# Query projections placed among the key and value projections, compressed scores one stage later, three weight splits from GpSimd to VectorE

**Profile.** One profiled execution on the slowest core, in us unless ns is written; L12 is line 12 of the kernel. 1 busy time (PEld: TensorE's weight loads), 2 busy tenths in 40 slices (PEclk: granted clock), 3 DMA queues, 4 the chain that ended last, 5 costly groups with the idle time before them and its releaser, 6 DMA issues.

```text
span 848.5 us, 10097 instructions; the slowest of 8 cores (842.3 to 848.5 us)
## 1 busy us (share of the span) xinstructions
PE 788.6 (93%) x4172; PEld 473.9 (56%) x4172; DVE 340.8 (40%) x556; ACT 270.2 (32%) x390; POOL 87.1 (10%) x42
## 2 busy tenths in 40 slices
PE   8999999999999999998999999798999999968585
PEld 5788888877788888876863223232434444312121
DVE  5644275336223455579732010400135628641200
ACT  5514285237323567675612030110200210141010
POOL 0000000002433223424300020000200000000000
PEclk9999999999999999999999989999999999989899
DMA  8935378229421122242169999999999999999996
GB/s 258 315 125 173 100 241 279 100 92 291 163 69 57 49 75 75 76 124 75 51 241 325 345 332 339 331 342 339 344 309 320 349 343 353 310 338 339 348 333 237
DMA packets 37285, 197.36 MB, mean 233 GB/s; under 512 B 3956, under 2 KB 6388, under 8 KB 20340
## 3 DMA queue, kind: packets, MB, share of 16 engines
q1 hardware_dynamic: 37240, 196.72, 69.3%
HBM read 196.18 MB, written 0.52 MB: 232 GB/s over the span
## 4 chain that ended last, share of the span: by engine, by line
PE 77%; DMA 10%; DVE 7%; ACT 4%; issue 2%; SPq 1%; ACTq 0%; DVEq 0%
PE G L569 69%; DMA w_more<-wall_in 6%; DMA w_raw<-wall_in 4%; PE pv L569 3%; PE turn_scores L705 2%; PE turn_scores L569 1%; PE side L569 1%; DVE conv L1607 1%; DVE products L1605 1%; SPq L497 1%; ACT w_parts L897 1%; DVE w_parts L1190 1%; ACT L984 0%; PE side L794 0%; DVE kpT L1376 0%
## 5 line engine op out<-in xcount | busy, mean ns | idle before, releaser
L569 PE MATMUL G<-x_hi,w_parts 128*128 128x512 f32 x512 | 165.3, 398 | 3.4 <-DVE x_lo L1195 2.3
L569 PE MATMUL G<-w_parts,x_hi 128*128 128x512 f32 x512 | 163.2, 400 | 5.5 <-ACT f_sg L985 3.1
L897 ACT ACTIVATE w_parts<-w_raw 128x1024 fp32r<-128x1024 f32 x96 | 100.3, 1054 | 78.3 <-PE G L569 61.5
L550 POOL TENSOR_TENSOR w_parts<-w_raw,w_parts 128x1024 fp32r<-128x1024 f32 x32 | 77.0, 2412 | 346.4 <-ACT w_parts L897 346.4
L569 PEld LDWEIGHTS G<-w_parts,x_hi 128*128 128x128 f32 x512 | 95.5, 190 | 29.4 <-issue 3.5
L569 PEld LDWEIGHTS G<-x_hi,w_parts 128*128 128x128 f32 x512 | 96.9, 189 | 26.1 <-issue 4.3
L1190 DVE TENSOR_TENSOR w_parts<-w_raw,w_parts 128x1024 fp32r<-128x1024 f32 x64 | 77.2, 1223 | 71.3 <-ACT w_parts L897 70.3
L569 PE MATMUL G<-w_parts,x_lo 128*128 128x512 f32 x256 | 100.8, 394 | 0.0
L569 PE MATMUL G<-x_lo,w_parts 128*128 128x512 f32 x256 | 100.3, 392 | 0.0
L569 PE MATMUL G<-w_more,a_whole 128*128 128x512 f32 (+1 forms) x224 | 82.8, 594 | 0.0
L569 PE MATMUL G<-w_raw,a_whole 128*128 128x512 f32 (+1 forms) x160 | 60.6, 607 | 1.3 <-ACT a_whole L1081 1.3
(11 more groups left out here) (278 smaller groups left out, 747.6 us busy)
## 6 DMA issues: line engine op xcount, KB each, us to landing
w_more<-wall_in SPq DMA_DIRECT2D x75, 1024.0 KB, 11.8
w_raw<-wall_in SPq DMA_DIRECT2D x57, 1024.0 KB, 11.1
w_raw<-wall_in SPq DMA_DIRECT2D x96, 512.0 KB, 5.5
x_raw_a<-xT_in SPq DMA_DIRECT2D x4, 512.0 KB, 9.9
x_raw_b<-xT_in SPq DMA_DIRECT2D x4, 512.0 KB, 14.3
xq<-xT_in SPq DMA_DIRECT2D x1, 1024.0 KB, 7.7
XQ<-xq_in SPq DMA_DIRECT2D x1, 768.0 KB, 11.9
par<-par_in SPq DMA_DIRECT2D x1, 686.5 KB, 17.6
```

Of the source, the lines that this page charges most:

```text
L550: pool.tensor_tensor(w_at(w_lo, i % SPLIT, 0, W_COLS), w_at(w_raw, i % RAW, 0, W_COLS), w_at(w_hi, i % SPLIT, 0, W_COLS).bitcast(F), ALU.s ...
L569: return pe.matmul(o, l, r, start=start, stop=stop)
L897: f(w_at(w_hi, i % SPLIT, 0, W_COLS), w_at(w_raw, i % RAW, 0, W_COLS), ACT.Copy).then_inc(S("w_hi"), 1)
```

**Old kernel.**

| what | us |
|---|---|
| time, median of 3 runs (lowest to highest) | 852.33 (849.81 to 852.7) |
| time of the profiled execution | 850.28 |
| its span on the slowest core, core 6 | 848.5 |
| spans of the 8 cores | 842.3 to 848.5 |
| TensorE busy of the span | 788.6 |
| VectorE, ScalarE, GpSimd busy | 340.8, 270.2, 87.1 |

**Computes.**

```
nq, kc, vc, ks, vs, kw, vw, ng, nz, hq, hf, hi, hz = split(x @ w_in)
kc, vc = compress(kc), compress(vc)          # gelu(blocks @ w1) @ w2
s   = q @ kc - slopes * distance             # compressed scores
p_c = masked_softmax(s);  o_c = p_c @ vc
o_s, o_w = attention on ks, vs and on kw, vw
a   = gate0 * o_c + gate1 * o_s + gate2 * o_w
hq  = silu(hq);  o = hgrn2(hq, k, log f, hi)
y   = concat(a * silu(nz), o * silu(hz)) @ w_out
```

**Modification.** The two nq pieces are no longer pieces of their own in the order: their 16 steps follow the six steps of ks1, kw0 and kw1, three, three, two, three, three, two at a time, and the eight steps of hq0 follow one by one the eight steps of vsw (`QUERIES_BEHIND`). hq0 gets a bank of its own, that of `pv`, which the compressed scores use later; hq1 now takes bank 3. The compression's small matmuls stand among vsw's steps, the gates behind hq0's fourth step, and the compressed scores behind hi0's first step in place of vsw's third. The low parts of hi0's first three steps are VectorE's. Four small buffers move, and the host lays `wall` out by the new list. What is computed is the same, matmul for matmul.

```diff
-    + [(n, "keys") for n in ("ks1", "kw0", "kw1")] + [("w1v", "w1"), ("nq0", "tokens"), ("nq1", "tokens")]
-    + [("vsw", "values"), ("hq0", "tokens"), ("hq1", "tokens"), ("hi0", "values")]
+    + [(n, "keys") for n in ("ks1", "kw0", "kw1")] + [("w1v", "w1")]
+    + [("vsw", "values"), ("hq1", "tokens"), ("hi0", "values")]
...
+QUERIES_BEHIND = {("ks1", 0): ("nq0", 3), ("ks1", 1): ("nq0", 3), ("kw0", 0): ("nq0", 2),
+                  ("kw0", 1): ("nq1", 3), ("kw1", 0): ("nq1", 3), ("kw1", 1): ("nq1", 2)}
+QUERIES_BEHIND |= {("vsw", part): ("hq0", 1) for part in range(8)}
...
-        work += [(name, kind, part) for part in range(KINDS[kind])]
-        last[name] = len(work) - 1
+        queries = []
+        for part in range(KINDS[kind]):
+            work.append((name, kind, part))
+            last[name] = len(work) - 1
+            other, n = QUERIES_BEHIND.get((name, part), (None, 0))
+            if n and other not in first:
+                first[other] = len(work)
+                queries.append(other)
+            for _ in range(n):
+                work.append((other, "tokens", len([w for w in work if w[0] == other])))
+                last[other] = len(work) - 1
...
-            turn = 0
+            turn = NT - 1 if name == "vsw" else 0
...
+        for other in queries:
+
+            b = NT if other == "hq0" else turn % NT
+            banks[other], before[other, 0], user[b] = (b,), user[b], (other, 0)
+            turn += b < NT
...
-ON_POOL = [FIRST["hi0"] <= i < FIRST["zs"] for i in range(STEPS)]
+ON_POOL = [FIRST["hi0"] + LEAD <= i < FIRST["zs"] for i in range(STEPS)]
...
-FOLD_AT = FIRST["nq0"] + 2
+FOLD_AT = LAST["w1v"] + 3
 GELU_AT, CMP_AT, CMP_TAKE_AT = FOLD_AT + 1, FOLD_AT + 3, FOLD_AT + 4
-GATES_AT = FIRST["vsw"]
-CMP_SCORES_AT = GATES_AT + 2
+GATES_AT = CMP_TAKE_AT + 1
+CMP_SCORES_AT = FIRST["hi0"]
...
                 if t == CMP_SCORES_AT:
                     pe.wait_ge(S("q_ready"), 2)
+                    pe.wait_ge(S("hq_staged"), 1)
```

More of the change, by code:

```diff
@@ L334, in build @@
         hidden = [at(a_at + 4096 + 1024 * n, f"hidden{n}", 2 * P) for n in range(2)]
[L335 to L338, removed]
+        gel_k = at(a_at + 6144, "gel_k", HALF)
+        gel_v = at(a_at + 6400, "gel_v", GROUPS * P)
+        w2_sb = at(a_at + 7424, "w2_sb", 2 * P)
+        fold = at(a_at + 8448, "fold", HALF)
         msk_f = at(a_at + 12288, "msk_f", MASKS)
@@ L1712 @@
     wa, wb, wz = np.split(np.asarray(od_w_in)[0], 3, axis=1)
-    ab = np.stack([row_steps(wb).reshape(NB, 8, P, W_COLS), row_steps(wa).reshape(NB, 8, P, W_COLS)], axis=1).reshape(-1, P, W_COLS)
-    z = own_steps(wz)
-    ab = np.concatenate([ab[0:16], z[0:8], ab[16:32], z[8:16], ab[32:64], z[16:32]])
     ple, gate = np.asarray(ple_w), np.asarray(ple_gate_w)
@@ L1718 @@
     z_steps = zs.reshape(KC, P, 2, W_COLS).transpose(0, 2, 1, 3).reshape(2 * KC, P, W_COLS)
-    wall = np.concatenate([
-        key_steps(w["kc"])[[0, 2, 1, 3]], key_steps(w["vc"]), key_steps(w["ks"])[:2], w1_steps(ev_cmp_w1_k), key_steps(w["ks"])[2:],
-        key_steps(w["kw"]), w1_steps(ev_cmp_w1_v), row_steps(w["nq"]), row_steps(np.concatenate([w["vs"], w["vw"]], axis=1)),
-        row_steps(w["hq"]), row_steps(w["hi"])[:8], key_steps(w["hf"]), row_steps(w["hi"])[8:], z_steps,
-        packed_steps(np.asarray(ev_w_out)[0]), packed_steps(ple[0]), packed_steps(gate[0]),
-        ab, own_steps(ple[1]), own_steps(np.asarray(od_w_out)[0]), own_steps(gate[1])])
+    keys = {n: key_steps(w[n]) for n in ("kc", "vc", "ks", "kw", "hf")}
+    steps = {f"{n}{j}": v[2 * j:2 * j + 2] for n, v in keys.items() for j in range(len(v) // 2)}
+    steps |= {"w1k": w1_steps(ev_cmp_w1_k), "w1v": w1_steps(ev_cmp_w1_v)}
+    rows = {"nq": w["nq"], "hq": w["hq"], "hi": w["hi"], "b": wb, "a": wa}
+    for n, v in rows.items():
+        each = row_steps(v)
+        steps |= {f"{n}{j}": each[8 * j:8 * j + 8] for j in range(len(each) // 8)}
+    steps |= {"vsw": row_steps(np.concatenate([w["vs"], w["vw"]], axis=1)), "zs": z_steps, "out0": packed_steps(np.asarray(ev_w_out)[0]),
+              "ple0": packed_steps(ple[0]), "gate0": packed_steps(gate[0])}
+    pairs = {"z": wz, "ple1_": ple[1], "out1_": np.asarray(od_w_out)[0], "gate1_": gate[1]}
+    for n, v in pairs.items():
+        each = own_steps(v)
+        steps |= {f"{n}{j}": each[len(each) // 2 * j:len(each) // 2 * (j + 1)] for j in range(PAIRS)}
+    wall = np.stack([steps[name][part] for name, _, part in WORK])
     def doubled(steps):
```

**Forecast.** TensorE was taken to bound up to zs, transfers after. Savings of 0.09 + 0.63 + 1.11 + 0.24 + 1.76 = 3.8 us, from 852.33, gave 848.5 us, range 845.4 to 851.6.

**Outcome.** Change in run time: -0.51%.

| what | before | changed |
|---|---|---|
| time, median, us | 851.9 (849.81 to 852.78) | 846.96 (846.14 to 848.97) |
| ratio, 95% interval | | 0.9949 [0.9933, 0.9966] |
| time of the profiled execution | 850.28 | 847.05 |
| its span, and that of all cores | 848.5 (842.3 to 848.5) | 845.3 (843.2 to 845.3) |
| TensorE busy of the span | 788.6 | 786.0 |

What follows compares the result with a forecast made beforehand.

Steps and rivals of the forecast that it cites:

- What bounds the kernel: From first key step to zs TensorE bounds, with four pauses around hq0, hq1 and hi0; from zs on, transfers.
- The four pauses of the earlier trace rows: Core 6: hq0's first matmul 0.93 us, its transpose 1.11, hi0's first matmul 0.24, hi0's second bank 1.76.
- nq among the key steps: Spreading nq's query steps among key steps saves at most its window's idle time on core 6, 0.09 us.
- vsw to the queries: The 0.93 us pause behind vsw shrinks to hq1's 0.3 us wait for VectorE's second copy; saved 0.63 us.
- hq0's transposes: The wait for VectorE's product behind the sigmoid goes, saving 1.11 us, but with nothing to spare.
- hi0's first step: Waits for GpSimd's low part (0.24 us) and for hq1's bank (1.76 us) both go.
- Compressed scores: Behind hi0's first step, VectorE's chain may slow beside GpSimd; taken as 0, ends 0 and 1.4 us.
- The gates: Half-clock stretch behind the 32 narrow matmuls, costing 1.7 us, left as is; ends -1.7 and +1.7 us.
- the first rival: Clock behind the gates stays up, as nq1's transposes no longer follow directly: 1.7 us more, 846.8 us; chance 0.18.
- the second: After zs, where all cores draw weights, half of the lead is given back: 850.4 us; chance 0.20.
- The third: Splits fail to supply short steps in w1v and hq1: ten steps, 10.1 us more, 858.6 us; chance 0.07.
- The sum and the median: Savings before zs total 3.8 us, kept to the end; median forecast 848.5 us, 0.45% less; chance 0.55.

Runs made afterwards that it cites:

- the run with nq alone a step earlier: Against the kernel before: only nq's steps spread, with folds, compressed blocks and gates one step earlier than in the nq-only variant; ratio 0.9974 [0.9958, 0.9989].
- The run with nq alone: Against the kernel before: only nq's steps spread, folds, gates and compressed scores placed as in the changed kernel, hq0 its own piece; ratio 0.9965 [0.9951, 0.9979].
- the run with other banks: The kernel before with hq0 in the third bank and hq1 in the fourth; ratio to before 0.9988 [0.9972, 1.0005].
- the run with GpSimd: The changed kernel with the low parts of hi0's first three steps on GpSimd again; ratio to before 0.9959 [0.9945, 0.9973].
- hq0 alone spread: Against the kernel before: only hq0's steps among vsw's, own bank, first hi0 low parts on VectorE, scores moved, nq0 and nq1 own pieces; ratio 0.9961 [0.9947, 0.9974].
- the run with the delay: The changed kernel with 17 unread matmuls of 512 columns, 3.9 us, behind hi0's first step; ratio to before 0.9992 [0.9981, 1.0003].

**Why the prediction was right, and where it was wrong.**

**What bounds the kernel: right in the place, wrong in the core.** The four pauses of the earlier trace rows and their releasers were read rightly. But they were taken on core 6, because it was the slowest of that execution. It is not the slowest for good: in 22 further executions of before on one chip the last core was core 6 and core 3 four times each, cores 0 and 1 three times, and each of the other four twice, and the mean spans of the eight cores lie within 2 us. "Core 0 can gain that much, but it isn't the slowest core" was the sentence that failed. The time is that of the latest of eight cores with chance pauses, so the mean over the cores is the better price of a term; this is an argument, as no run here isolates it.

**nq among the key steps: the step that failed.** Priced at 0.09 us from the window's 38.31 of 38.40; measured 1.1 us on the mean of two profiles, 2.2 us in the time of the run with nq alone a step earlier, which holds the transposes' 0.5 as well. The window showed TensorE busy and the DMA at 0.86, and the conclusion was drawn from the first number. The second should have been held against what a query step asks for, 380 GB/s.

**vsw to the queries: right.** Saved 0.67 us for 0.63 forecast, with the wait of hq1 that was foretold, 0.27 us for 0.3. The run with nq alone and the one a step earlier show that the gates in this place do the same.

**hq0's transposes: gone as forecast, mis-sized.** On the mean of the cores 0.5 us were there to save, not 1.11: late weights on top of the load made the pause, and four of eight cores, with the same table load, had none. And "nothing to spare" was too dark: the product was through 0.39 us ahead of the transposes, not 0.07. Its low part took 1.23 us, not 1.33, it started before that was quite done (194.81 against 193.67 + 1.23 = 194.90), and TensorE came a little later than taken.

**hi0's first step: gone as forecast, mis-sized and by another cause.** 1.35 us on the mean for 2.00. Neither the free bank alone (the run with other banks) nor VectorE's quicker low parts (the run with GpSimd) is what did it; with hq0 alone spread, too, both waits go, as only eight query steps stand in a row then. ScalarE still waits for weights behind them (core 6 of the changed kernel: 2.6 us in all), but too little to reach TensorE, but for the one wait of 0.66 us in the run with the delay. That the buffers filled ahead carry these eight steps is an inference.

**Compressed scores: right.** The chain was taken at 0 with ends of 0 and 1.4 us. On core 6 TensorE's waits from 72 to 260 us have no row at all. One instruction did slow beside GpSimd, and the chain took 2.55 us in place of 1.8: line 1312 took 1.09 us where line 1292 had 0.36, on all eight cores, while the six products took 1.04 as before. The rule of the Trainium skill (GPSIMD Engine Reference, Specifications) that instructions with two SBUF inputs contend agrees with both: line 1312 reads two SBUF tiles, the products one and a PSUM bank.

**The gates: rightly left as they were.** In the first profile of the changed kernel four cores instead of seven were slowed, which looks like the first rival; over all profiles it is 18 of 24 before and 29 of 48 now, at 1.2 us on the mean for both. The prediction treated it as one case or the other for the slowest core; it is drawn anew on each core, and what the transposes of nq1 behind the gates had to do with it, the rival's reason, isn't visible.

**Rivals two and three.** The lead is kept (the run with the delay), so the second falls. The third, short steps that the splits can't feed, did not come about in w1v or hq1: no wait over 0.2 us stands there. Something like it held TensorE up in before, where the splits were late not by their own pace but because their weights were.

**The sum and the median.** 3.8 us forecast, 3.6 in the table of pauses, 4.4 to 5.0 in the time. The rest, 0.8 to 1.4 us, isn't assigned: with chance pauses on eight cores the slowest of them may gain more than the mean when the chances get fewer, but no run here isolates that.

**What to carry over.**

Price a term over all cores and, where it can be had, over more than one execution, before the slowest core of one profile is taken for the kernel. Hold the bytes of a step against its time on the bounding engine: a run of steps that asks for more than the DMA delivers costs chance pauses downstream, under other names (a product, a low part), and mending one of these alone moved the wait to the next. Short, transfer-heavy steps placed among long ones took these pauses away together here.

**What was not expected of the hardware.**

- The fall of TensorE's clock to 1.2 GHz behind 32 narrow matmuls (3.6 us of them) comes by chance on each core of each execution, 47 of 72 in nine profiles; behind four runs of eight with full steps between, none of 16.
- In nq the DMA engines of before were at 0.97 to 1.01 busy on all eight cores (125 to 140 us) and moved 323 to 341 GB/s per core.
- A wide subtraction of two SBUF tiles on VectorE, 0.36 us alone, took 1.08 or 1.09 beside GpSimd's split on all 24 cores of three profiles; products with one input in PSUM didn't change.
